# First projection of an encoder trunk by quarters of the contraction, x read once

### What is the reference?

```python
def rms_norm(x, g):
    y = x * lax.rsqrt(jnp.mean(x * x, axis=-1, keepdims=True) + NORM_EPS)
    return y * g

def layer_ab(x, norm_g, w_in, rel_bias, f_bias, w_out):      # x: 1 x 1024 x 1024, f32
    proj = rms_norm(x, norm_g) @ w_in
    qa, ka, va, qb, kb, vb, f_logit, gate = split_cols(
        proj, [W_A, W_A, W_A, W_B, W_B, W_B, N_HEADS_B, W_A + W_B])
    log_f = jax.nn.log_sigmoid(f_logit + f_bias)
    ya = chunked_relbias_attention(qa, ka, va, rel_bias)     # own chunk and 8 before
    yb = forgetting_attention(qb, kb, vb, log_f)             # all keys up to the query
    y = jnp.concatenate([ya, yb], axis=-1) * jax.nn.silu(gate)
    return x + y @ w_out
# then layer_c: rms_norm, a projection, rotary sliding-window attention with sinks,
# a SiLU gate, an output projection and the residual; at the end a last rms_norm
```

### Which lines change?

The first stage goes over the eight tiles four times, a quarter of k (two k of 128) each time, with all eight banks open. x comes in 16 pieces of two tiles and a quarter of k (256 KB), the four quarters of the first weights between them. The norm weight is applied within the two splitting instructions. x is no longer loaded by rows for the squares: ScalarE and VectorE square the turned pieces, GpSimd adds them over k, and TensorE sums over the partitions by a matmul with a column of ones. ScalarE's square root and VectorE's reciprocal become GpSimd's power -0.5, in all norms; one refining step stays on VectorE. The lo part of weight block 1 moves from GpSimd to VectorE. All five lists of words have a new order.

```diff
-STAT_BATCHES = ((0,), (1,), (2, 3), (4, 5), (6, 7))
+DUOS, QUARTERS = NT // 2, 4
+STAT_BATCHES = ((0, 1), (2, 3), (4, 5), (6, 7))
+SQUARED = {"scalar": (0, 2), "vector": (1, 3)}
...
+FIRST_LO = "VV"
...
-    takes = "PP" if n < TAIL else TAIL_LO[n - TAIL]
+    takes = FIRST_LO if n == 1 else "PP" if n < TAIL else TAIL_LO[n - TAIL]
 TENSOR_ORDER
-idle V.0.6:a V.0.6:b V.0.7:a V.0.7:b V.0.0:a V.0.0:b V.0.1:a V.0.1:b V.0.2:a V.0.2:b V.0.3:a V.0.3:b V.0.4:a V.0.4:b
-V.0.5:a V.0.5:b Q.0.0:a Q.0.0:b roots.0 Q.0.1:a Q.0.1:b roots.1 roots.2 K.0.0:a K.0.0:b K.0.1:a K.0.1:b cumulate
+idle V.0.6:a V.0.7:a V.0.1:a V.0.0:a V.0.3:a V.0.4:a V.0.2:a V.0.5:a V.0.6:b V.0.7:b V.0.1:b V.0.0:b V.0.3:b V.0.4:b
+V.0.2:b V.0.5:b V.0.6:c V.0.7:c V.0.1:c V.0.0:c V.0.3:c V.0.4:c V.0.2:c V.0.5:c V.0.6:d V.0.7:d V.0.1:d V.0.0:d
+first.sums.0 V.0.3:d V.0.4:d V.0.2:d V.0.5:d first.sums.1 first.sums.2 Q.0.0:a first.sums.3 Q.0.0:b Q.0.1:a roots.0
...
 VECTOR_ORDER
+first.lo.1.3 first.lo.2.3 first.lo.3.3 first.square.3.3 lo.1.0 first.stats.0 halves lo.1.1 negate V.0.6 V.0.7
...
 GPSIMD_ORDER
-zeros lo.1.0 lo.1.1 lo.2.0 fold lo.2.1 ones lo.3.0 pack lo.3.1 lo.4.0 lo.4.1 lo.5.0 lo.5.1 lo.6.0 lo.6.1 lo.7.0 lo.7.1
+first.add.0.1 first.add.1.1 first.add.2.1 first.add.3.1 first.add.0.2 first.add.1.2 first.add.2.2 first.add.3.2
+first.add.0.3 first.add.1.3 first.root.0 first.add.2.3 first.add.3.3 first.root.1 first.root.2 first.root.3 lo.2.0
...
 SYNC_ORDER
-x.0 x.1 first.0 x.2 first.1 first.2 first.3 x.3 rows.0 rows.1 x.4 x.5 x.6 x.7 rows.2 rows.3 rows.4 load.1 rows.5
-rows.6 square rows.7 load.2 load.3 pads load.4 sums bias.0.0 bias.0.1 load.5 bias.0.3 halo.0 load.6 bias.0.4 bias.1.0
+x.0.0 first.0 x.1.0 x.2.0 x.3.0 first.1 x.0.1 x.1.1 x.2.1 x.3.1 first.2 x.0.2 x.1.2 x.2.2 x.3.2 x.0.3 first.3 x.1.3
+x.2.3 x.3.3 load.1 load.2 square load.3 pads load.4 sums bias.0.0 load.6 bias.0.1 bias.0.3 load.5 halo.0 bias.0.4
...
-load.19 bias.3.5 load.20 halo.3 residual load.21 load.22 load.23 load.24 load.25 load.26 load.27 table load.28 load.30
-load.29 gates.0 load.31 gates.1 load.32 gates.2 gates.3 last
+bias.3.4 load.20 bias.3.5 load.19 halo.3 residual load.21 load.22 load.23 load.24 load.25 load.26 load.27 load.28
+load.29 gates.0 load.30 gates.1 load.31 gates.2 load.32 gates.3 table last
...
-            for m in range(per // 2 * part, per // 2 * (part + 1)):
+            for m in range(per // parts * part, per // parts * (part + 1)):
...
-        def act_square_x(n):
-            act.wait_ge(s_xn[n % 4], 16 * (n // 4 + 1))
-            t = FIRST_TILES[n]
-            nc.scalar.activation(XN[n % 4][:], XN[n % 4][:], ACT.Square, accum_out=ss[:, t:t + 1]).then_inc(s_ss, 1)
...
+        def first_square(eng, d, q):
+            ks, rows, tokens = unit(d, q)
+            each = slice(ks.start, ks.stop)
+            done = s_sq[squared(d)]
+            eng.wait_ge(s_x[d][q], 16)
+            if q > 1:
+                eng.wait_ge(s_added, added_number(d, q - 1))
+            if squared(d) == "scalar":
+                nc.scalar.activation(square_place(d, q)[:], rows[:, each, :], ACT.Square).then_inc(done, 1)
+            else:
+                nc.vector.tensor_tensor(square_place(d, q)[:], rows[:, each, :], rows[:, each, :], ALU.mult).then_inc(done, 1)
+
+        def pool_add(d, q):
+            pool.wait_ge(s_sq[squared(d)], square_number(squared(d), d, q))
+            if q > 1:
+                pool.wait_ge(s_added, added_number(d, q - 1))
+            nc.gpsimd.tensor_tensor(SUMS[d][:], SUMS[d][:], SQ[d][:], ALU.add).then_inc(s_added, 1)
+            if q == QUARTERS - 1:
+                pool.wait_ge(s_added, added_number(d, q))
+                nc.gpsimd.tensor_tensor(SUMS[d][:, 0, :], SUMS[d][:, 0, :], SUMS[d][:, 1, :], ALU.add).then_inc(s_whole, 1)
...
+        def pe_sums(d):
+            pe.wait_ge(s_whole, d + 1)
+            if d == 0:
+                pe.wait_ge(s_zero, 2)
+            for n in range(2):
+                mm = nc.tensor.matmul(sum_columns(d)[:, n:n + 1], SUMS[d][:, 0, P * n:P * n + P], column[:],
+                                      start=True, stop=True)
+            mm.then_inc(s_ss, 1)
+
+        def act_first_hi(d, q):
+            ks, rows, tokens = unit(d, q)
+            act.wait_ge(s_x[d][q], 16)
+            for k in ks:
+                ins = nc.scalar.activation(hT0[:, HI, k, tokens], rows[:, k, :], ACT.Copy, scale=g0[:, k:k + 1])
+            ins.then_inc(s_hhi, 1)
...
+        def dve_first_lo(d, q):
+            ks, rows, tokens = unit(d, q)
+            dve.wait_ge(s_hhi, unit_number(d, q))
+            for k in ks:
+                ins = nc.vector.scalar_tensor_tensor(hT0[:, LO, k, tokens], rows[:, k, :], g0[:, k:k + 1],
+                                                     hT0[:, HI, k, tokens].bitcast(F32), ALU.mult, ALU.subtract)
+            ins.then_inc(s_hlo, 1)
...
-            nc.scalar.activation(sd[:, a], var[:, a], ACT.Sqrt).then_inc(s_sqrt, 1)
...
-            nc.vector.reciprocal(r0[:, a], sd[:, a]).then_inc(s_norm, 1)
...
+            pool.wait_ge(s_norm, 5 * batch + 1)
+            nc.gpsimd.tensor_tensor(r0[:, a], var[:, a], power[:, 0:a.stop - a.start], ALU.pow).then_inc(s_norm, 1)
...
+            sp.dma_start(XT[d][:, ks, :], xt[FIRST_TILES[2 * d] // 2][:, ks, :]).then_inc(s_x[d][q], 16)
```

More of the change, by code:

```diff
@@ L184 @@
+values1.5 probs1.6 probs1.7 O1.1.1.0123:a y1.45 values1.6 O1.1.1.0123:b values1.7 O1.0.1.45:a O1.0.1.45:b y1.67
+O1.1.1.45:a O1.1.1.45:b O1.0.1.67:a O1.0.1.67:b O1.1.1.67:a O1.1.1.67:b last
 """
 SCALAR_ORDER = """
-first.hi.0 first.split.0 first.split.1 first.split.2 first.split.3 first.hi.1 first.hi.2 first.hi.3 first.square.0
-first.square.1 first.root.0 first.hi.4 first.hi.5 first.root.1 first.hi.6 first.square.2 first.hi.7 first.square.3
-V.0.6 V.0.7 hi.1.0 first.root.2 first.square.4 hi.1.1 first.square.5 V.0.0 first.root.3 round.0 first.square.6
@@ L191 @@
[L191 to L195, removed]
@@ L201 @@
[L201 to L205, removed]
+first.split.0 first.hi.0.0 first.hi.1.0 first.square.0.0 first.hi.2.0 first.hi.3.0 first.split.1 first.hi.0.1
@@ new lines @@
+first.hi.1.1 first.square.2.0 first.hi.2.1 first.hi.3.1 first.square.0.1 first.split.2 first.hi.0.2 first.square.2.1
+first.hi.1.2 first.hi.2.2 first.square.0.2 first.hi.3.2 first.hi.0.3 first.square.2.2 first.split.3 first.hi.1.3
+first.hi.2.3 first.square.0.3 first.square.2.3 first.hi.3.3 hi.1.0 hi.1.1 V.0.6 V.0.7 V.0.1 round.0 hi.2.0 V.0.0 V.0.3
+V.0.4 roots.0 hi.2.1 round.1 V.0.2 V.0.5 hi.3.0 Q.0.0 roots.1 hi.3.1 exps Q.0.1 logs hi.4.0 roots.2 K.0.1 hi.4.1 K.0.3
+K.0.0 K.0.2 G.0.1 exp.0.0 G.0.0 V.1.4 probs.0.0 V.1.6 exp.0.1 probs.0.1 exp.0.2 V.1.5 V.1.2 exp.0.3 probs.0.2 hi.5.0
@@ L206 @@
+exp1.2 probs1.1 hi.30.0 exp1.3 probs1.2 G1.2.1 hi.29.1 probs1.3 rot.5 exp1.4 hi.30.1 hi.31.0 exp1.5 probs1.4 y1.0123
+hi.31.1 G1.3.1 probs1.5 exp1.6 exp1.7 hi.32.0 probs1.6 probs1.7 y1.45 hi.32.1 y1.67 last
 """
 VECTOR_ORDER = """
-first.weigh.0 first.weigh.1 first.lo.0 first.split.0 first.weigh.2 first.split.1 first.split.2 first.split.3
-first.lo.1 first.weigh.3 first.lo.2 first.lo.3 first.weigh.4 first.stats.0 first.weigh.5 first.lo.4 first.lo.5 negate
-first.weigh.6 first.weigh.7 first.lo.6 first.stats.1 halves first.lo.7 V.0.6 first.stats.2 V.0.7 V.0.0 first.stats.3
@@ L213 @@
[L213 to L217, removed]
@@ L233 @@
-probs1.6 O1.0.1.0123 probs1.7 added1.6 gated1.6 y1.45 added1.7 gated1.7 O1.1.1.0123 y1.67 O1.1.1.45 O1.0.1.45
-O1.0.1.67 O1.1.1.67 last
+first.split.0 first.lo.0.0 first.lo.1.0 first.square.1.0 first.lo.2.0 first.square.3.0 first.lo.3.0 first.split.1
+first.lo.0.1 first.lo.1.1 first.lo.2.1 first.lo.3.1 first.square.1.1 first.split.2 first.square.3.1 first.lo.0.2
+first.square.1.2 first.lo.1.2 first.lo.2.2 first.lo.3.2 first.square.3.2 first.split.3 first.lo.0.3 first.square.1.3
+first.lo.1.3 first.lo.2.3 first.lo.3.3 first.square.3.3 lo.1.0 first.stats.0 halves lo.1.1 negate V.0.6 V.0.7
@@ new lines @@
+first.stats.1 first.stats.2 V.0.1 first.stats.3 V.0.0 V.0.3 V.0.4 prepare.Q.0.0 V.0.2 V.0.5 forget Q.0.0 prepare.Q.0.1
+logs Q.0.1 cumulate prepare.K.0.1 K.0.1 prepare.K.0.3 scan K.0.3 prepare.K.0.0 K.0.0 prepare.K.0.2 K.0.2 rows.0.0
+prepare.G.0.0 G.0.1 G.0.0 V.1.4 rows.0.1 probs.0.0 rows.0.2 added.0.0 V.1.6 gated.0.0 probs.0.1 rows.0.3 added.0.1
+V.1.5 gated.0.1 probs.0.2 rows.0.4 V.1.2 added.0.2 V.1.3 gated.0.2 rows.0.5 prepare.Q.1.0 V.1.7 probs.0.3 probs.0.4
+Q.1.0 added.0.3 prepare.Q.1.1 prepare.K.1.0 Q.1.1 prepare.K.1.1 gated.0.3 added.0.4 K.1.0 gated.0.4 K.1.1 probs.0.5
@@ new lines @@
+prepare.K.1.3 K.1.3 rows.1.0 prepare.K.1.2 added.0.5 gated.0.5 rows.1.1 probs.1.0 K.1.2 added.1.0 V.2.5 rows.1.2 G.1.1
+gated.1.0 prepare.G.1.0 G.1.0 V.2.7 probs.1.1 V.2.1 added.1.1 rows.1.3 probs.1.2 gated.1.1 V.2.3 V.2.4 added.1.2
+rows.1.4 V.2.0 rows.1.5 gated.1.2 probs.1.3 V.2.2 probs.1.4 V.2.6 added.1.3 prepare.Q.2.1 gated.1.3 prepare.Q.2.0
```

(135 more changed lines are left out.)

184 lines of the change are left out of this document (71 added, 113 removed).

### What did one profiled run look like?

One profiled execution on the slowest core, in us unless ns is written; L12 is line 12 of the kernel. 1 busy time (PEld: TensorE's weight loads), 2 busy tenths in 40 slices (PEclk: granted clock), 3 DMA queues, 4 the chain that ended last, 5 costly groups with the idle time before them and its releaser, 6 DMA issues.

```text
span 377.4 us, 6792 instructions; the slowest of 8 cores (370.6 to 377.4 us)
## 1 busy us (share of the span) xinstructions
PE 354.4 (94%) x2478; PEld 333.0 (88%) x2478; DVE 242.1 (64%) x645; ACT 219.4 (58%) x438; POOL 157.2 (42%) x127
## 2 busy tenths in 40 slices
PE   6699999999999999999999999999999999949992
PEld 5599988999999999999889999999988898839881
DVE  3898759645366555433726773554886987855865
ACT  3569882654485356323337464454676769947953
POOL 0004544500574536420055023654617259736990
PEclk9699999999999999999999999999999999996997
DMA  7999820606522265105413460427697689990301
GB/s 200 317 330 331 224 75 5 220 4 150 156 89 81 23 133 155 30 0 164 117 57 111 121 125 10 133 43 199 172 243 174 183 221 259 257 332 23 125 17 56
DMA packets 19985, 53.42 MB, mean 142 GB/s; under 512 B 5472, under 2 KB 7520, under 8 KB 19952
## 3 DMA queue, kind: packets, MB, share of 16 engines
q1 hardware_dynamic: 19808, 52.96, 50.8%
q10 hardware_dynamic: 144, 0.03, 0.0%
HBM read 51.64 MB, written 0.56 MB: 138 GB/s over the span
## 4 chain that ended last, share of the span: by engine, by line
PE 81%; DMA 9%; DVE 4%; ACT 3%; issue 1%; SPq 1%; DVEq 0%; ACTq 0%
PE J L721 58%; PE PV L1108 6%; PE T L1015 6%; PE S L1084 5%; DMA WRRAW<-in_w_out 3%; DMA WRAW<-in_w_in 3%; DMA WVFRAW<-in_w_first 3%; PE S L721 2%; PE T L721 2%; DVE L L1160 1%; PE PV L1122 1%; PE PV L1379 1%; PE PV L721 1%; DVE KX L858 1%; ACT W L627 1%
## 5 line engine op out<-in xcount | busy, mean ns | idle before, releaser
L632 POOL TENSOR_TENSOR W<-WRAW,W 128x1024 fp32r<-128x1024 f32 x45 | 108.1, 2419 | 139.7 <-ACT W L627 139.3
L721 PE MATMUL J<-W,hT 128*128 128x256 f32 x792 | 104.8, 289 | 0.9 <-DVE W L632 0.8
L721 PE MATMUL J<-hT,W 128*128 128x512 f32 (+2 forms) x576 | 101.1, 331 | 0.0
L721 PEld LDWEIGHTS J<-W,hT 128*128 128x128 f32 x792 | 99.5, 195 | 1.5 <-DVE W L632 1.0
L721 PEld LDWEIGHTS J<-hT,W 128*128 128x128 f32 x576 | 88.3, 189 | 7.2
L627 ACT ACTIVATE W<-WRAW 128x1024 fp32r<-128x1024 f32 x48 | 49.4, 1054 | 4.9 <-DMA WRAW<-in_w_in 4.8
L1020 ACT ACTIVATE PT<-T 128x512 fp32r<-128x512 f32 (+2 forms) x56 | 24.6, 486 | 25.3 <-PE T L1015 21.3
L1128 ACT ACTIVATE L<-L,negm 128x640 f32<-128x640 f32 (+2 forms) x24 | 23.3, 970 | 22.5 <-DVE negm L1160 22.5
L808 ACT ACTIVATE KX<-J 64x512 fp32r<-64x512 f32 (+1 forms) x32 | 16.8, 526 | 28.1 <-DVE J L735 27.9
L1024 DVE TENSOR_TENSOR PT<-T,PT 128x512 fp32r<-128x512 f32 (+2 forms) x56 | 28.6, 546 | 2.6 <-ACT PT L1020 2.4
L632 POOL TENSOR_TENSOR WR<-WRRAW,WR 128x1024 fp32r<-128x1024 f32 x11 | 26.1, 2397 | 8.0 <-ACT WR L627 8.0
(11 more groups left out here) (192 smaller groups left out, 549.8 us busy)
## 6 DMA issues: line engine op xcount, KB each, us to landing
WRAW<-in_w_in SPq DMA_DIRECT2D x48, 512.0 KB, 6.6
WRRAW<-in_w_out SPq DMA_DIRECT2D x16, 512.0 KB, 7.2
xt<-in_xt SPq DMA_DIRECT2D x8, 512.0 KB, 12.0
XN<-in_x_rows SPq DMA_DIRECT2D x8, 512.0 KB, 12.0
BIAS_B<-cum_forget SPq DMA_DIRECT2D x8, 512.0 KB, 6.7
HK<-in_ext_bias SPq DMA_DIRECT2D x8, 192.0 KB, 4.1
WVFRAW<-in_w_first SPq DMA_DIRECT2D x4, 264.0 KB, 10.2
X<-in_x_rows SPq DMA_DIRECT2D x2, 512.0 KB, 6.7
```

The lines of the kernel that those rows point to most:

```text
L632: eng.tensor_tensor(parts[LO], raw, parts[HI].bitcast(F32), ALU.subtract)\
L721: mm = nc.tensor.matmul(bank_of(gr)[:, 0:width(gr)], lhsT, rhs, start=(m == 0), stop=(m == per - 1))
```

### What were the times without the change?

| what | us |
|---|---|
| median of 3 runs | 378.71 (378.27 to 379.27) |
| span of the profiled execution | 377.4, slowest core; the eight cores 370.6 to 377.4 |
| TensorE busy | 354.4 (94%) |
| VectorE busy | 242.1 (64%) |
| ScalarE busy | 219.4 (58%) |
| GpSimd busy | 157.2 (42%) |
| chain that ended last | TensorE 81%, DMA 9%, VectorE 4%, ScalarE 3% |
| read from HBM | 51.64 MB |

### Did it help?

The edit cost 5.8% of the run time.

The changed kernel takes 400.06 us (median of 4 runs, 399.41 to 400.75) against 378.6 us before (4 runs, 378.27 to 379.27): 1.0577 times as long, 95% interval 1.0543 to 1.0611. Some executions, most of them on the second occasion, had cores at a lower clock throughout: the ratios leave them out, as does the 386.73 us of the kernel without additions (387.61 us with its one such run), and for the two kernels that have no ratio I compare the median span of the cores whose mean clock was above 0.95, with the same of the kernel before beside them.

What follows compares the result with a forecast made beforehand. TensorE was taken to set the end from its first real matmul on. From 378.7 us, 7.8 us of first-stage gain came off, 1 us of root waiting and 0.4 us for the late load were added: 372.3 us, range 367.5 to 376.5.

Steps and rivals of the forecast that it cites:

- VectorE would need some 5 us for a quarter: First stage: eight lo pieces, two squares and a weight split per quarter, against TensorE's 5.8 us, so TensorE should stay fed.
- keeping pace: First stage: GpSimd adds twelve 512-column pieces at about 1.2 us each, keeping up except at the end.
- 7.8 us were forecast to be gained: End of the first stage: expected at 31 us instead of 38.82 us, 7.8 us earlier.
- The start: Kernel start: first pieces there near 5 us, split near 7 us when the idle matmuls end, leaving no gap.
- One microsecond of waiting for the root chain: Before the first evacuation: addition, sum, power and three small steps follow the last quarter, charged 1 us.
- the way to the other side: Near 31 us: late roots leave TensorE waiting, its clock falls, late loads lengthen a wait; 380.5 us, chance of slower 0.07.
- The new order of words: All the other words: permuted, with some waits lost and some gained.
- the 5.2 MB expected: First-stage loads: all 5.2 MB were to land by about 20 us.
- the late part of the kernel, charged with 0.4 us: Late DMA wait from 325.62 us: hangs on slots TensorE frees, so moves along, at a charge of 0.4 us.
- the late weight load's 12.55 us: DMA wait from 325.62 us in the chain: 12.55 us long, expected to move along with TensorE.

### Why was the prediction wrong?

**The main cause: GpSimd's additions hold VectorE up.** The prediction was 372.3 us; the kernel took 400.06 us. In the first stage VectorE makes every lo piece that TensorE needs, from two operands in SBUF. While GpSimd ran its additions of squares, which read SBUF too, the lo pieces went from 0.47 us to as much as 1.5 us and VectorE's squares from 0.68 us to as much as 1.79 us. With the additions left out the kernel took 386.7 us and no lo piece was over 0.49 us. With additions whose result nobody used it took 398.4 us. So it is their presence that costs 11.7 us of the 21.5 us, and their presence and result together 12.6 to 13.3 us. The Trainium skill, SBUF — State Buffer, "Who interferes with whom", says that a VectorE instruction with two inputs in SBUF contends with a GpSimd instruction that reads SBUF, and calls the contention an exclusive lock. The trace agrees: VectorE's steps on two columns, beside additions of 1.27 and 0.73 us, ended when the additions did. VectorE's splitting of the transposed probabilities, with one of its two inputs in PSUM, was not held: the longest of its 56 instructions took 693 ns, and 692 ns before, though GpSimd was busy for 46% of the span. The kernel before had two-input instructions in its first stage as well, but GpSimd worked 0.31 us in its second 10 us and not at all in its third.

**The step that failed first** was that VectorE would need some 5 us for a quarter and TensorE stay fed, with GpSimd "keeping pace" at 1.2 us for an addition. Each engine was costed alone. The rates were nearly right: without additions VectorE needs, for a quarter, 8 x 0.47 + 2 x 0.68 + 0.70 = 5.8 us, just TensorE's own 5.8 us, and the stage ended at 35.0 us. The miss of 0.8 us in this lies in the 256-column pieces, 0.47 us and not half of 0.64 us. The Trainium skill, VectorE: DVE Perf Modes, "The TRN2 errata — SBUF-src ops pay a fixed extra latency per instruction", has a fixed cost in each instruction; here a lo piece of 256 columns took 0.47 us and a square of 512 took 0.68 us, which agrees, though the two are different instructions. With the additions there was no spare time to lose: TensorE waited 7.3 us for lo pieces (1.4 us without additions) and ran part of the stage at a granted clock of 0.65 to 0.74. GpSimd's additions took 1.48 us each on average. The stage ended at 44.5 us, 5.7 us after that of before, where 7.8 us were forecast to be gained.

**The start was put too early.** The first pieces were expected near 5 us and the first product near 7 us. ScalarE split the first weights at 7.09 us and the matmuls began at 9.5 us, 1.9 us after the idle ones ended. This alone turned some 2.5 us of the forecast gain into nothing. Even the variant without additions, with the old order of words behind the stage and the roots by ScalarE, had the first Q group only 4.7 us earlier than a core of before.

**One microsecond of waiting for the root chain was too little, by the same cause.** From the end of the stage to the first Q group the changed kernel needed 5.1 us; before it needed none. Without additions it was 1.1 us, as charged. Of the 4.0 us between them, 2.9 us are four small steps of VectorE that additions held: 1.22, 0.57, 1.12 and 0.69 us in place of 0.16 or 0.17 us each.

**The power on GpSimd had no price in the sum.** The power itself is short, 0.6 to 0.7 us, but GpSimd starts its next split of weights at once, and VectorE's next step, 0.16 us alone, then took up to 2.35 us. With ScalarE's roots in its place the kernel without additions went from 1.0244 to 1.0074 times before, 6 to 7 us; with the old order of words as well it was 8.9 us. This falls at the norms of the last layer too: there two held steps of 2.35 and 2.23 us stand right before a 3.1 us wait of TensorE. How much of the 6 to 9 us is the holding, and how much the power's own time and the hand-over between engines, was not measured apart.

**The clock.** The start, with few gaps, kept the clock at 1.00 up to 20 us, as forecast (0.66 before). Then TensorE did 37 matmuls in 10 us while it waited for lo pieces, and the granted clock was 0.65; between 40 and 50 us it was busy for 5.8 us, and the next 10 us ran at 0.55, close to the lower of its two levels, 1.2 GHz. There 12 matmuls of 192 columns took 2.88 us, and 1.58 us at full clock. From the first Q group on, the same work took 23.4 us at a mean clock of 0.80 and 18.0 us before at 1.00: 5.4 us of the loss, and a result of these waits, since the clock stayed at 1.00 without additions. The prediction named a falling clock, after a wait for the late roots, as the way to the other side, with 380.5 us. The second fall came that way: TensorE waited 1.3 us for the sums and 2.9 us for the first evacuation just before it. The first fall, in the middle of the stage, came from the lo pieces, and the prediction had no wait there.

**The new order of words was taken as neutral.** It was not: with the order of before behind the stage, and without additions, cores at full clock were 7.7 us behind in place of 10.8 us; with ScalarE's roots as well, 1.2 us ahead in place of 3.7 us behind. So it costs 3 to 5 us. The parts add up to 12.6 us for the additions and 12.0 us for power and order together (from 10.8 us behind to 1.2 us ahead), less 1.2 us that the quarters gain: 23.4 us against 21.5 us measured. The difference is about that between two ways to compare: the kernel without additions is 9.2 us behind by its ratio and 10.8 us by the cores' spans. Which words of the order cost is not settled.

**What held:** the loads nearly kept up (283 GB/s and 307 GB/s from 10 to 30 us, then almost none; by 20 us 4.3 MB of the 5.2 MB expected), and the late part of the kernel, charged with 0.4 us, hardly lost: from the first transposes of probabilities to the last projection it took 277.4 us before (79.65 to 357.01) and 278.6 us after (99.51 to 378.06). That is in part luck. The prediction took the late weight load's 12.55 us for a wait that moves along; TensorE's wait behind it was 5.0 us, near 335 us, and it is gone, and waits of 3.1 and 2.1 us for VectorE stand in its place. So 19.9 us of the 21.1 us by which the last projection is late were lost in the first 100 us.

### What carries over to other kernels?

Before idle GpSimd is given work, look at what VectorE does at that time and where its operands lie. In this kernel VectorE's instructions with all inputs in SBUF and GpSimd's additions took turns, so the work was added to VectorE's time, and since VectorE feeds TensorE it was on the path; instructions with an input in PSUM ran on. A short operation on GpSimd in the middle of a VectorE chain cost here what was left of GpSimd's next instruction, 2.4 us for a split of weights. Cost an engine that feeds TensorE with its neighbours running, and judge a restaged start and a new order of the rest in separate runs.
